# State-space mixer: moving the cosine product of the scans from VectorE to GpSimd

## The chip, the cores and the metric

The kernel runs on one core of a Trainium2 chip. The metric is the device time of one execution in microseconds (us); the time of a kernel is the median of its runs. Only one stage of the program is touched, some 129 us of 4284.

## What is computed, cut to what matters

The program runs two transformer-like blocks on 256 tokens of 2048 features. The second block has a mixer with two halves, a depthwise convolution of 31 taps (1024 channels) and a diagonal state-space model (1024 channels, in 64 groups of 16 channels with 64 complex states each):

```
bu = jnp.einsum("blgh,gph->blgp", uf.astype(jnp.complex64), b_bar)
a = jnp.broadcast_to(lam_bar, bu.shape)
_, states = lax.associative_scan(combine, (a, bu), axis=1)
y = jnp.real(jnp.einsum("blgp,ghp->blgh", states, c))
y = y + d.astype(F32).reshape(SSM_GROUPS, SSM_GROUP) * uf
```

The kernel splits the complex rate into its modulus, which is scanned, and its phase. It turns the inputs back by the phase of each time step, scans the real and the imaginary part with the real modulus as rate, and turns the result forward again. The turns are products with tables of cosines and sines over states and time, which an earlier stage has left in DRAM (`trig_saved`).

## The kernel before, in words

The stage is `local_mixers_stage` (line 1793), called by `second_block`. The 1024 channels go in HT = 8 groups of 128, numbered 0 to 7; a group has 512 complex states, held as four quarters of 128 partitions with a real and an imaginary part of T = 256 steps each, 2048 float32 values on each partition. Each engine has its own written-out program in the block, a loop over the groups f, and semaphores tie them together:

- SyncE (line 1816) loads the cosine and sine table of a group into one of two slots of `trig`; from group 2 on it waits until both output products of group f - 2 are done.
- TensorE (line 1857) makes for each group, in this order: `taps` (the convolution, 124 small matmuls with diagonal weights), `inputs(f + 1)` (16 matmuls: the B product of the next group into PSUM, once VectorE's two products of group f have read the PSUM banks), `fold` (4 matmuls that add the two halves of the convolution), and `outputs(f - 1)` (32 matmuls: the C product, from `oc` and `os` of the group before). `outputs` waits for both products and signals `y`.
- ScalarE (line 1832) builds the diagonal weights of the taps two groups ahead (31 activations, line 1840), gathers the convolution's sums and adds the bias.
- VectorE (line 1915) does for each group: `p1` and `p2` (lines 1933 and 1934: the B product in PSUM by cosine and by sine), two additions into `bt` (lines 1936 and 1937, both operands in SBUF), eight scans into `v` (line 1944), `skip(f - 1)` (line 1919: the C product of the group before, plus D times the input; it waits for `y`), and `oc` (line 1949: `v` by cosine).
- GpSimd (line 1824) makes one product for each group: `os` (line 1829: `v` by sine). It waits for VectorE's `oc` of the same group, and for `y` of the group before, because `os` has one buffer.

There is one `v`: before the scans of group f, VectorE waits (line 1940) until GpSimd has read `v` of group f - 1. The stage ends with `skip(7)`; the next stage begins with a Gelu over the whole result (line 1958), for which ScalarE waits on the end of the block.

Two helpers stand in rows below for what they show of the engines: `make_lo` (line 207) is a VectorE subtraction with both operands in SBUF, used by all linear stages, and `sum_tiles` (lines 647 and 650) is a chain of GpSimd products and sums that runs beside the linear stage behind the mixer.

Of the kernel before, what the change touches and what calls it, by code (L numbers as in the profile page):

```python
# [27 lines left out]
ALU = mybir.AluOpType  # L28
# [3 lines left out]
P = 128  # L32
T = 256
# [12 lines left out]
HT = HY // P  # L46
# [41 lines left out]
def spread(ap, axis, n):  # L88

    v = ap.unsqueeze(axis)  # L90
    shape = list(v.shape)
    shape[axis] = n
    return v.broadcast_to(shape)
# [1699 lines left out]
def local_mixers_stage(core, s5, proj, conv):  # L1793
# [4 lines left out]
    s = {n: core.sem(f"mix_{n}") for n in ("glu", "first_diag", "diag", "conv", "gathered", "folded", "convolved", "bu", "turned",  # L1798
                                           "rotated", "scanned", "out_c", "out_s", "y", "skip")}
    trig_landed = [core.sem(f"mix_trig_landed{n}") for n in range(2)]  # L1800
    pad = CONV31 - 1
    FOUR, HALF_P = 4, P // 2
    halves = [slice(a * HALF_P, (a + 1) * HALF_P) for a in range(2)]
    with ExitStack() as own:
        sb = lambda name, shape: own.enter_context(nc.sbuf_tensor(f"mix_{name}", shape, F32))
# [1 line left out]
        diag, unit = sb("diag", [P, 2, CONV31, HALF_P]), sb("unit", [P, HALF_P])  # L1807
        both = sb("both", [P, 2, T])
        trig = sb("trig", [P, 2, FOUR, 2, T])
        p1, p2, bt, v = (sb(n, [P, FOUR, 2, T]) for n in ("p1", "p2", "bt", "v"))  # L1810
        oc, os = sb("oc", [P, FOUR, 2, T]), sb("os", [P, FOUR, 2, T])
        sin = lambda f: spread(trig[:, f % 2, :, 0, :], 2, 2)
        cos = lambda f: spread(trig[:, f % 2, :, 1, :], 2, 2)
        with nc.Block() as block:
            @block.sync
            def _(sp):
                for f in range(HT):
                    if f >= 2:
                        sp.wait_ge(s["out_c"], f - 1)
                        sp.wait_ge(s["out_s"], f - 1)  # L1820
                    sp.dma_start(trig[:, f % 2], core.trig_saved[f]).then_inc(trig_landed[f % 2], 16)

            @block.gpsimd
            def _(pool):
                for f in range(HT):
                    pool.wait_ge(s["out_c"], f + 1)
                    if f:
                        pool.wait_ge(s["y"], f)
                    pool.tensor_tensor(os[:], v[:], sin(f), ALU.mult).then_inc(s["out_s"], 1)

            @block.scalar
            def _(act):
# [81 lines left out]
            @block.vector  # L1914
            def _(dve):
                def skip(f):
                    dve.wait_ge(s["y"], f + 1)
                    u = proj[:, 2 * HT + f, :]
                    dve.scalar_tensor_tensor(u, u, core.prm["ssm_d"][:, f:f + 1], ps[:, 4, 0:T],
                                             ALU.mult, ALU.add).then_inc(s["skip"], 1)  # L1920

                dve.memset(c[:, :, 0:pad], 0.0)
                dve.tensor_tensor(c[:, :, pad:], proj[:, 0:HT, :], proj[:, HT:2 * HT, :], ALU.mult).then_inc(s["glu"], 1)
                dve.tensor_tensor(unit[:], core.cst["ident"][:, 0:HALF_P], core.cst["ident"][:, HALF_P:], ALU.add).then_inc(
                    s["first_diag"], 1)
                dve.wait_ge(s["first_diag"], 1)
                dve.tensor_tensor(diag[:, 0], spread(unit[:], 1, CONV31), spread(core.prm["conv_w"][:, 0:CONV31], 2, HALF_P),
                                  ALU.mult).then_inc(s["first_diag"], 1)
                bu = ps[:, 0:FOUR, :].rearrange("p q (a t) -> p q a t", a=2)
                for f in range(HT):  # L1930
                    dve.wait_ge(s["bu"], f + 1)
                    dve.wait_ge(trig_landed[f % 2], 16 * (f // 2 + 1))
                    dve.tensor_tensor(p1[:], bu, cos(f), ALU.mult)
                    dve.tensor_tensor(p2[:], bu, sin(f), ALU.mult).then_inc(s["turned"], 1)
                    dve.wait_ge(s["turned"], f + 1)
                    dve.tensor_tensor(bt[:, :, 0, :], p1[:, :, 0, :], p2[:, :, 1, :], ALU.add)
                    dve.tensor_tensor(bt[:, :, 1, :], p1[:, :, 1, :], p2[:, :, 0, :], ALU.subtract).then_inc(s["rotated"], 1)
                    dve.wait_ge(s["rotated"], f + 1)
                    if f:
                        dve.wait_ge(s["out_s"], f)  # L1940
                    for q in range(FOUR):
                        rate = s5.r[:, FOUR * f + q:FOUR * f + q + 1].broadcast_to([P, T])
                        for a in range(2):
                            ins = dve.tensor_tensor_scan(v[:, q, a, :], rate, bt[:, q, a, :], 0.0, ALU.mult, ALU.add)
                    ins.then_inc(s["scanned"], 1)
                    dve.wait_ge(s["scanned"], f + 1)
                    if f:
                        skip(f - 1)
                    dve.tensor_tensor(oc[:], v[:], cos(f), ALU.mult).then_inc(s["out_c"], 1)
                skip(HT - 1)  # L1950


# [451 lines left out]
def second_block(core, out):  # L2404
# [7 lines left out]
    with ExitStack() as mixers:  # L2412
# [17 lines left out]
        with scans:  # L2430
            local_mixers_stage(core, s5, proj, conv)
# [218 lines left out]
```

## Time and profile before

| | us |
|---|---|
| median of 3 runs (4276.46 to 4289.01) | 4280.64 |
| the profiled execution | 4285.37 |
| its span, first to last instruction | 4283.6 |
| mean granted TensorE clock of the span | 0.958 |
| the mixer stage, 1905.8 to 2035.0 us of the span | 129.2 |

Over the whole span TensorE is busy 91%, VectorE 66%, ScalarE 48% and GpSimd 5%. The page's shares are averages over many stages; the change touches one of them, so that stage is read by itself: by its busy times, then by the order in which VectorE's and GpSimd's instructions start and end. In a timeline row the first number is the start in us from the span's beginning, the second the time from the start of the first to the end of the last of the instructions merged in it, and brackets at the end give idle time ahead of it and what ended it. In a row of a view that groups instructions, the numbers behind the bar are total us and mean ns of one.

### The profile page before, as it was taken

To read this page: it belongs to the slowest core of one execution; us is meant where nothing else is said; L and a number is where in the kernel's file an instruction comes from. 1 tells how busy PE (TensorE), PEld (TensorE's weight loads), DVE (VectorE), ACT (ScalarE), POOL (GpSimd) and SP (SyncE) were. 2 spreads that over 40 slices of the span, in tenths; PEclk is the share of its full clock that TensorE was granted. 3 is DMA by queue.
4 is the path that set the end of the run, shared out by engine and by line. 5 is a ranking of instruction groups with operands and counts; after the bars stand their busy time and mean duration, and the time that the engine had idled before them with its cause. 6 is when DMAs were issued, how large, how long until landed. Compare 5 with 4: busy or idle time off the path is not lost. (4 is left out here: it accounts for less than half of the span.)

```text
span 4283.6 us, 66352 instructions
## 1 busy us (share of the span) xinstructions
PE 3877.2 (91%) x22156; PEld 3171.7 (74%) x22156; DVE 2815.2 (66%) x5280; ACT 2064.3 (48%) x3828; POOL 203.6 (5%) x242
## 2 busy tenths in 40 slices
PE   6699968778999999887699998998799999999998
PEld 0467744567888888774588877877688888888887
DVE  0553435777888667679686557687966666666667
ACT  0442330235666555455455434444955555555554
POOL 3011100000000000103100000000000000000000
PEclk9899979988999999998899999999999999999999
DMA  9686720034766666441255535555066665666665
GB/s 340 230 302 248 264 92 0 1 106 152 214 214 211 190 188 189 153 150 60 99 177 185 180 110 167 168 184 184 5 200 205 203 203 186 188 189 187 190 189 159
DMA packets 199380, 735.10 MB, mean 172 GB/s; under 512 B 22903, under 2 KB 22936, under 8 KB 197400
## 3 DMA queue, kind: packets, MB, share of 16 engines
q1 hardware_dynamic: 173992, 639.97, 47.6%
q0 software_dynamic: 25200, 92.64, 5.9%
q8 instruction: 116, 1.90, 0.2%
q14 instruction: 72, 0.59, 0.1%
HBM read 715.74 MB, written 16.78 MB: 171 GB/s over the span
## 5 line engine op out<-in xcount | busy, mean ns | idle before, releaser
L207 DVE TENSOR_TENSOR weights_lo<-ring,weights_hi 128x512 fp32r<-128x512 f32 x2240 | 1528.0, 695 | 978.1 <-ACT weights_hi L200 962.5
L200 ACT ACTIVATE weights_hi<-ring 128x512 fp32r<-128x512 f32 x2240 | 1396.4, 630 | 1373.9 <-PE ps L846 1308.4
L846 PE MATMUL ps<-expert_parts,weights_hi 128*128 128x512 f32 x4224 | 1466.9, 395 | 34.3 <-DVE weights_lo L207 26.8
L846 PE MATMUL ps<-expert_parts,weights_lo 128*128 128x256 f32 x4224 | 1142.6, 281 | 0.0
L846 PEld LDWEIGHTS ps<-expert_parts,weights_hi 128*128 128x128 f32 x4224 | 780.7, 189 | 205.2 <-issue 36.4
L846 PEld LDWEIGHTS ps<-expert_parts,weights_lo 128*128 128x128 f32 x4224 | 797.7, 189 | 20.4
L846 PE MATMUL ps<-mlp_parts,weights_hi 128*128 128x512 f32 x1024 | 354.0, 394 | 16.7 <-PEq L604 15.8
L846 PE MATMUL ps<-hidden,weights_hi 128*128 128x512 f32 x1024 | 351.5, 392 | 0.6 <-DVE weights_lo L207 0.6
L846 PE MATMUL ps<-mlp_parts,weights_lo 128*128 128x256 f32 x1024 | 277.4, 281 | 0.0
L846 PE MATMUL ps<-h_parts,weights_hi 128*128 128x512 f32 x704 | 266.1, 406 | 11.8 <-DVE weights_lo L207 11.8
L846 PE MATMUL ps<-hidden,weights_lo 128*128 128x256 f32 x1024 | 276.3, 280 | 0.0
L846 PEld LDWEIGHTS ps<-mlp_parts,weights_hi 128*128 128x128 f32 x1024 | 189.1, 189 | 55.5 <-issue 17.7
L846 PEld LDWEIGHTS ps<-hidden,weights_hi 128*128 128x128 f32 x1024 | 187.8, 188 | 38.4 <-DVE weights_lo L207 0.9
L846 PEld LDWEIGHTS ps<-mlp_parts,weights_lo 128*128 128x128 f32 x1024 | 193.8, 189 | 5.3
L377 PE MATMUL ps<-ada_ring,silu_c 128*32 128x512 f32 x768 | 148.9, 625 | 53.0 <-DMA ada_ring<-in_w_ada 52.9
L846 PEld LDWEIGHTS ps<-hidden,weights_lo 128*128 128x128 f32 x1024 | 192.5, 188 | 5.4
L846 PE MATMUL ps<-h_parts,weights_lo 128*128 128x256 f32 x704 | 193.2, 283 | 0.0
L846 PEld LDWEIGHTS ps<-h_parts,weights_hi 128*128 128x128 f32 x704 | 133.3, 190 | 75.1 <-issue 45.0
L846 PE MATMUL ps<-att_parts,weights_hi 128*128 128x512 f32 x512 | 176.1, 393 | 3.9 <-PEq L677 2.4
L846 PE MATMUL ps<-in_parts,weights_hi 128*128 128x512 f32 x384 | 136.7, 401 | 15.8 <-DVE weights_lo L207 8.5
L846 PEld LDWEIGHTS ps<-h_parts,weights_lo 128*128 128x128 f32 x704 | 133.5, 190 | 8.8
L846 PE MATMUL ps<-att_parts,weights_lo 128*128 128x256 f32 x512 | 138.1, 280 | 0.0
(460 smaller groups left out, 4972.7 us busy)
## 6 DMA issues: line engine op xcount, KB each, us to landing
ring<-in_w_mlp SPq DMA_DIRECT2D x256, 512.0 KB, 3.7
ring<-in_w_u SPq DMA_DIRECT2D x256, 512.0 KB, 4.1
ring<-in_w_v_tab SPq DMA_DIRECT2D x256, 512.0 KB, 3.7
ada_ring<-in_w_ada POOLq DMA_DIRECT2D x124, 512.0 KB, 6.5
ring<-in_w_mix SPq DMA_DIRECT2D x88, 512.0 KB, 5.6
ada_ring<-in_w_ada SPq DMA_DIRECT2D x68, 512.0 KB, 5.2
ring<-in_w_out SPq DMA_DIRECT2D x64, 512.0 KB, 3.7
ring<-in_w_in SPq DMA_DIRECT2D x48, 512.0 KB, 4.0
```

Source lines behind the costliest of these rows:

```text
L200: act.activation(core.hi[:, g % SLOTS], core.ring[:, slot, at:at + QUARTER], ACT.Copy).then_inc(core.rounded, 1)
L207: dve.tensor_tensor(core.lo[:, g % SLOTS], core.ring[:, slot, at:at + QUARTER], core.hi[:, g % SLOTS].bitcast(F32), ALU.subtract).then_inc ...
L377: mm = pe.matmul(self.core.ps[32 * j:32 * j + 32, self.bank(part), :], self.cond[:, k, :], self.ring[:, slot, (j % 2) * BANK:(j % 2 + 1) * ...
L846: mm = pe.matmul(out, part[:, g % SLOTS, k, :], moving, start=at == 0 and part is core.hi, stop=last and part is core.hi)
```

## The change

GpSimd makes both output products, `os` and behind it `oc`, for the groups 0 to 6; VectorE makes `oc` of group 7 alone. `v` gets a second buffer. GpSimd starts when the scans are done and no longer waits for VectorE's `oc`. VectorE's wait ahead of the scans is now for both products of group f - 2. SyncE's waits and TensorE's are as before; the events that they wait for are signalled by another engine.

```diff
@@ -1807,7 +1807,8 @@
-        p1, p2, bt, v = (sb(n, [P, FOUR, 2, T]) for n in ("p1", "p2", "bt", "v"))
+        p1, p2, bt = (sb(n, [P, FOUR, 2, T]) for n in ("p1", "p2", "bt"))
+        v = sb("v", [P, 2, FOUR, 2, T])
@@ -1823,10 +1824,12 @@
             @block.gpsimd
             def _(pool):
                 for f in range(HT):
-                    pool.wait_ge(s["out_c"], f + 1)
+                    pool.wait_ge(s["scanned"], f + 1)
                     if f:
                         pool.wait_ge(s["y"], f)
-                    pool.tensor_tensor(os[:], v[:], sin(f), ALU.mult).then_inc(s["out_s"], 1)
+                    pool.tensor_tensor(os[:], v[:, f % 2], sin(f), ALU.mult).then_inc(s["out_s"], 1)
+                    if f < HT - 1:
+                        pool.tensor_tensor(oc[:], v[:, f % 2], cos(f), ALU.mult).then_inc(s["out_c"], 1)
@@ -1936,17 +1939,18 @@
                     dve.wait_ge(s["rotated"], f + 1)
-                    if f:
-                        dve.wait_ge(s["out_s"], f)
+                    if f >= 2:
+                        dve.wait_ge(s["out_s"], f - 1)
+                        dve.wait_ge(s["out_c"], f - 1)
                     for q in range(FOUR):
                         rate = s5.r[:, FOUR * f + q:FOUR * f + q + 1].broadcast_to([P, T])
                         for a in range(2):
-                            ins = dve.tensor_tensor_scan(v[:, q, a, :], rate, bt[:, q, a, :], 0.0, ALU.mult, ALU.add)
+                            ins = dve.tensor_tensor_scan(v[:, f % 2, q, a, :], rate, bt[:, q, a, :], 0.0, ALU.mult, ALU.add)
                     ins.then_inc(s["scanned"], 1)
-                    dve.wait_ge(s["scanned"], f + 1)
                     if f:
                         skip(f - 1)
-                    dve.tensor_tensor(oc[:], v[:], cos(f), ALU.mult).then_inc(s["out_c"], 1)
+                dve.wait_ge(s["scanned"], HT)
+                dve.tensor_tensor(oc[:], v[:, (HT - 1) % 2], cos(HT - 1), ALU.mult).then_inc(s["out_c"], 1)
                 skip(HT - 1)
```

## Rows read from the trace of the kernel before

**Rows 1.** Busy time of each engine in the mixer stage, granted clock, DMA share, GB/s.

```profile
1905.80:2035.00 129.20, 97.14 (x1408) 57.80 (x1408) 118.91 (x116) 79.99 (x234) 36.32 (x8) 0.85 0.18 67
```

**Rows 2.** Timeline of VectorE, one period of a group in mid-stage.

```profile
1951.79 0.48 DVE L1919 SCALAR_TENSOR_TENSOR proj<-proj,params,ps 128x256 f32<-128x256 f32 x1
1952.19 2.28 DVE L1949 TENSOR_TENSOR mix_oc<-mix_v,mix_trig 128x2048 f32<-128x2048 f32 x1
1954.39 2.28 DVE L1933 TENSOR_TENSOR mix_p<-ps,mix_trig 128x2048 f32<-128x2048 f32 x1
1956.59 2.28 DVE L1934 TENSOR_TENSOR mix_p<-ps,mix_trig 128x2048 f32<-128x2048 f32 x1
1958.90 1.25 DVE L1936 TENSOR_TENSOR mix_bt<-mix_p 128x1024 f32<-128x1024 f32 x1
1960.07 1.21 DVE L1937 TENSOR_TENSOR mix_bt<-mix_p 128x1024 f32<-128x1024 f32 x1
1961.32 4.77 DVE L1944 TENSOR_TENSOR_SCAN mix_v<-s_r,mix_bt 128x256 f32<-128x256 f32 x8
```

**Rows 3.** Timeline of GpSimd, its products of groups 0 and 2.

```profile
1924.75 4.55 POOL L1829 TENSOR_TENSOR mix_os<-mix_v,mix_trig 128x2048 f32<-128x2048 f32 x1 [109.52 <-DVE mix_oc L1949]
...
1954.55 4.52 POOL L1829 TENSOR_TENSOR mix_os<-mix_v,mix_trig 128x2048 f32<-128x2048 f32 x1 [9.82 <-DVE mix_oc L1949]
```

**Rows 4.** Timeline of VectorE, from the scans of group 0 to the first `skip`.

```profile
1917.57 4.77 DVE L1944 TENSOR_TENSOR_SCAN mix_v<-s_r,mix_bt 128x256 f32<-128x256 f32 x8
1922.37 2.29 DVE L1949 TENSOR_TENSOR mix_oc<-mix_v,mix_trig 128x2048 f32<-128x2048 f32 x1
...
1930.31 1.21 DVE L1937 TENSOR_TENSOR mix_bt<-mix_p 128x1024 f32<-128x1024 f32 x1
1931.56 4.77 DVE L1944 TENSOR_TENSOR_SCAN mix_v<-s_r,mix_bt 128x256 f32<-128x256 f32 x8
1937.39 0.48 DVE L1919 SCALAR_TENSOR_TENSOR proj<-proj,params,ps 128x256 f32<-128x256 f32 x1 [1.07 <-PE ps L1878]
```

**Rows 5.** A later stage: GpSimd's sums of squares beside VectorE's splits (timelines, groups of instructions).

```profile
2111.02 7.01 POOL L647 TENSOR_TENSOR mem_squares<-mem 128x4096 f32<-128x4096 f32 x1 [80.21 <-DMA mem<-in_mem]
...
2111.83 11.70 DVE L207 TENSOR_TENSOR weights_lo<-ring,weights_hi 128x512 fp32r<-128x512 f32 x2 [0.76 <-ACT weights_hi L200]
...
2118.50 5.02 DVE L207 TENSOR_TENSOR weights_lo<-ring,weights_hi 128x512 fp32r<-128x512 f32 x1
...
L650 POOL TENSOR_TENSOR mem_squares<-mem_squares 128x2048 f32<-128x2048 f32 x1 | 4.9, 4866 | 0.1
...
L207 DVE TENSOR_TENSOR weights_lo<-ring,weights_hi 128x512 fp32r<-128x512 f32 x2240 | 1528.0, 695 | 978.1 <-ACT weights_hi L200 962.5
```

**Rows 6.** Timelines at the stage's end: groups 6 and 7 on three engines.

```profile
2011.96 4.55 POOL L1829 TENSOR_TENSOR mix_os<-mix_v,mix_trig 128x2048 f32<-128x2048 f32 x1 [9.81 <-DVE mix_oc L1949]
...
2017.51 1.21 DVE L1937 TENSOR_TENSOR mix_bt<-mix_p 128x1024 f32<-128x1024 f32 x1
2018.76 4.77 DVE L1944 TENSOR_TENSOR_SCAN mix_v<-s_r,mix_bt 128x256 f32<-128x256 f32 x8
...
2026.32 4.49 POOL L1829 TENSOR_TENSOR mix_os<-mix_v,mix_trig 128x2048 f32<-128x2048 f32 x1 [9.81 <-DVE mix_oc L1949]
...
2030.95 1.08 PE L1878 MATMUL ps<-mix_oc,s_cc 128*32 128x256 f32 x8 [12.37 <-POOL mix_os L1829]
```

**Rows 7.** TensorE at the lower clock: busy times of 3 us of taps; timeline of group 3.

```profile
1911.00:1914.00 3.00, 3.00 (x32) 1.93 (x35) 3.00 (x2) 3.00 (x10) 0.00 (x0) 0.50 0.47 197
...
1958.92 2.09 PE L1864 MATMUL ps<-proj,s_b 32*128 32x256 f32 x16 [3.64 <-DVE mix_p L1934]
1960.95 1.12 PE L1901 MATMUL ps<-mix_both,mix_unit 128*64 128x256 f32 x4
1962.00 1.08 PE L1878 MATMUL ps<-mix_oc,s_cc 128*32 128x256 f32 x8
...
1964.56 0.99 PE L1878 MATMUL ps<-mix_oc,s_cc 128*32 128x256 f32 x8
```

**Rows 8.** DMA issues of the stage: engine, operation, count, KB each, median us to landing.

```profile
mix_trig<-trig_saved SPq DMA_DIRECT2D x8, 1024.0 KB, 4.8
```

## Prediction

> **What bounds the stage now.** I read the busy times first. In the 129.20 us of the mixer VectorE is busy 118.91, TensorE 97.14, ScalarE 79.99 and GpSimd 36.32 [rows 1], so VectorE is the engine to follow. Its timeline shows a period without a gap: `skip`, `oc`, `p1`, `p2`, two additions, eight scans [rows 2]. Let S(f) be the end of the scans of group f: S(0) = 1917.57 + 4.77 = 1922.34, S(1) = 1936.33 [rows 4], S(3) = 1961.32 + 4.77 = 1966.09 [rows 2], S(7) = 2023.53 [rows 6]. From S(3) to S(7) a period is 57.44 / 4 = 14.36 us. `oc` holds VectorE for 2.20 us of it, start to start. Taking it away looks like 2.2 us saved for each of seven groups. The question is what GpSimd's second product costs.
>
> **What the two engines do to each other.** GpSimd's product takes 4.5 us and runs beside `p1` and `p2`, which keep their 2.28 [rows 2, 3]; each of these reads one operand from PSUM and one from SBUF. The first addition is where the product's end falls. It and the second addition read two SBUF operands. In group 1 GpSimd ends at 1929.30 [rows 3] and the second addition starts at 1930.31 [rows 4]; in group 3 the ends are 1959.07 and 1960.07 [rows 2, 3], in group 7 2016.51 and 2017.51 [rows 6]: 1.01, 1.00 and 1.00 us. Whatever the overlap, the addition finishes a fixed time behind GpSimd's end. A later stage shows the same without doubt. VectorE's split, also with both operands in SBUF, is 0.695 us on average. While GpSimd squares from 2111.02 to 2118.03, a split that starts at 2111.83 lasts until its follower starts at 2118.50; that one, beside the next GpSimd sum (4.87 us), takes 5.02 [rows 5]. So a VectorE instruction with two SBUF operands and a GpSimd product exclude one another, and whoever comes second waits for the other's end. GpSimd also gets in between two VectorE instructions that stand back to back, as here.
>
> This agrees with the Trainium skill, SBUF — State Buffer, section "Who interferes with whom": a VectorE instruction with two SBUF inputs contends with a GpSimd instruction that reads SBUF, and the later one fully blocks. As worded, a blocked addition would begin only at the release and the next would follow a whole 1.17 us (its start-to-start) behind it; the rows give 1.00, some start-up being hidden. By the wording the sum below would be about 1 us larger (6 x 0.17).
>
> **The change, step by step.**
>
> *VectorE's `oc`, groups 0 to 6: removed.* 2.20 us each.
>
> *GpSimd's start: moved forward.* It waits for the scans instead of `oc`. It started 0.08 us behind `oc` (1952.19 + 2.28 = 1954.47, start 1954.55) [rows 2, 3], so I put `os` at S + 0.08 and its end at S + 4.63.
>
> *GpSimd's `oc`: added.* Same size as `os`: 4.5 us, and a gap between the two of 0 to 0.1; it ends at S + 9.16. Nothing else is in GpSimd's queue in this stage.
>
> *What it meets.* Without `oc`, VectorE has `skip` at S + 0.03, `p1` 0.40 later, `p2` 2.20 later, the first addition 2.31 later [rows 2]: at S + 4.94. By then `oc` has been running on GpSimd for 0.3 us, so the addition stands until S + 9.16. The second addition starts 1.01 later, the scans 1.25 later, and end 4.77 later [rows 2]: S(f + 1) = S(f) + 16.2. The period grows from 14.36 to 16.2 us. Scans beside GpSimd are in no row. They need no price here: GpSimd is done when they start, and begins again when they end. Were they to overlap, each costs between nothing and the rest of a product.
>
> *Group 1* has no `skip` ahead. `p1` follows the scans at 1922.37, and the first addition comes at 1922.37 + 2.20 + 2.31 = 1926.88, when `os` (until 1926.97) is still running. Whoever goes first at that point, one product and one addition follow: S(1) is 1938.3 to 1938.5, against 1936.33, so +2.1.
>
> *Waits that go.* The first `skip` stood 1.07 us for TensorE, until 1937.39 [rows 4]. With S(1) at 1938.4 that wait is covered: -1.07. The wait for `v` is free on both sides: two buffers, product f - 2 long done.
>
> *Groups 2 to 7:* 6 x (16.2 - 14.36) = +11.0.
>
> *The end.* Before, TensorE began `outputs(7)` 7.42 us behind S(7) (2030.95 - 2023.53) [rows 6]. Now `os` starts at S + 0.08, VectorE's `oc` wants to start at S + 0.43 and is shut out until S + 4.6, ends some 2.15 later, and TensorE starts 0.14 behind it, as it did behind `os`: S + 6.9. -0.5.
>
> *What is covered.* The table's load waits for both products, thus S + 9.2 instead of behind the old `os`, and lands 4.8 us later [rows 8], at S + 14; `p1` of that group comes at S + 16.6. If the cover of 2.6 us went, each late us would be a us of period. TensorE's outputs begin at S + 9.2 and take 3.5 us at the lower clock (1962.00 to 1965.55) [rows 7]; `y` is there at S + 12.8, ahead of `skip` and of GpSimd's next `os` at S + 16.2. ScalarE needs 79.99 / 8 = 10 us a group [rows 1]. The second `v` costs space alone.
>
> **Sum:** 2.1 - 1.07 + 11.0 - 0.5 = +11.6 us. Bounds: with GpSimd's fixed parts overlapped the period may be 16.0, with a gap of 0.1 and the slower end of its rows 16.35, so +10.4 to +12.5. The profiled execution has 4285.37 us (span 4283.6) and would have 4296.9. It lies 4.7 above the median of the runs shown; on the median of 4280.64 the sum is 4292.2 us, 0.27% more.
>
> **Rivals.**
>
> *1. No exclusion worth the name: faster.* Then the period is 0.40 + 2.20 + 2.31 + 1.17 + 1.25 + 4.80 = 12.1 us [rows 2, 4]. The first `skip` would still wait until 1937.39, as ScalarE and TensorE set that point [rows 4]; S(2) = 1949.5, S(7) = 2010.1, 13.4 earlier, and without exclusion `outputs(7)` starts at S + 4.7, 2.7 earlier: -16.1 us, 4264.5. For it: `p1` and `p2` run undisturbed. Against it: three hand-overs at 1.00 us and the stretched splits. 0.06.
>
> *2. VectorE wins the hand-over between GpSimd's two products: slower.* If `oc` on GpSimd really takes hold 0.3 us later than I assume, the first addition goes ahead, `oc` runs from S + 6.1 to S + 10.5 in between, the second addition behind it: scans at S + 11.65, period 16.4. The sum becomes 2.0 - 1.07 + 6 x 2.06 - 0.5 = +12.8, 4293.4: just over 0.3%. It decides only from that 0.3 us on. 0.12.
>
> *3. TensorE stays at the lower clock and becomes the bound: slower.* At a granted clock of 0.50, the 1.2 GHz level, 32 taps take 3.0 us, so 124 take 11.6; inputs 2.1, fold 1.1, outputs 3.5 [rows 7]: 18.3 to 19 a group, over 16.2. Then 6 x 2.5 more, about +27, 4307. It needs the low level through whole groups. TensorE will idle for 2 to 3 us twice a group, ahead of inputs and ahead of outputs; an idle of 3.64 went before the low rows [rows 7]. Against: the stage's mean was 0.85 with idle stretches of that size already in it [rows 1]. 0.05.
>
> **Numbers.** A measurement of this kernel tells about 0.3% (12.8 us) from no change; the runs shown lie 12.5 us apart. The main case (0.73) has +11.6, so it falls within 0.3% somewhat more often than over it: 0.43 to 0.30. Rival 2 is split evenly, rival 3 is slower, rival 1 faster, and 0.04 is left for what I have not seen. In all: faster 0.07, same 0.50, slower 0.43. The range takes the bounds of the main case and rival 2, widened by some 5 to 6 us for the runs' scatter: 4284 to 4301; rivals 1 and 3 lie outside.
>
> **What would show it.** Right: `L1936` at about 5.4 us mean instead of 1.27, starting some 0.3 us behind the start of GpSimd's second product; `L1937`'s start 1.0 us behind that product's end; scans 16.2 us apart; VectorE's last `oc` some 6.3 us long; `L1933`, `L1934` and the scans unchanged. Wrong: additions of 1.2 us beside running products (rival 1), a long `L1937` or scans longer than 4.77 (another order), `skip` or GpSimd waiting for `L1878` (rival 3), `p1` waiting for the table.

## Result and the profile after

The changed kernel takes 4295.92 us (median of 9 runs, 4288.13 to 4301.15), the kernel before 4282.85 us (9 runs, 4276.46 to 4289.01). The ratio is 1.003 with a 95% interval of 1.002 to 1.0041: slower, by 0.2 to 0.4%. The difference of the medians is 13.1 us, 0.31%; forecast were 11.6 us, 0.27%. The prediction called 0.3% the least difference that a measurement of this kernel can tell from none: the forecast stood just inside it, the medians stand just outside, and the interval holds both.

The busy times of the changed kernel, in the mixer stage (from VectorE's first clearing to the start of its last `skip`) and in the stretch behind it up to the group norm's first VectorE instruction:

```profile
1907.79:2047.34 139.55, 99.06 (x1408) 58.83 (x1408) 135.16 (x108) 80.36 (x233) 68.57 (x15) 0.84 0.17 62
2047.34:2087.41 40.07, 30.34 (x145) 25.98 (x146) 19.68 (x36) 25.52 (x40) 0.00 (x0) 0.81 0.33 105
```

By the same marks in the kernel before:

```profile
1905.90:2034.23 128.33, 97.06 (x1408) 57.70 (x1408) 118.43 (x115) 79.98 (x233) 36.32 (x8) 0.85 0.18 67
2034.23:2073.05 38.82, 29.09 (x145) 25.23 (x146) 19.94 (x36) 25.81 (x40) 0.00 (x0) 0.87 0.35 109
```

So 11.22 of the 13.7 us by which the two profiled spans differ (4297.3 against 4283.6) lie in the stage and 1.25 behind it. The rest lies ahead of the stage (1.89 us later) and far behind it (0.66 us shorter), where the program is the same.

VectorE (the third of the busy times) is "busier" by 17 us in the stage, although seven instructions of 2.28 us were taken from it. That is the first thing to read here: an instruction that has started and stands counts as busy. One period in mid-stage, VectorE and then GpSimd, answering to [rows 2] and [rows 3]:

```profile
1956.23 0.45 DVE L1922 SCALAR_TENSOR_TENSOR proj<-proj,params,ps 128x256 f32<-128x256 f32 x1
1956.61 2.28 DVE L1936 TENSOR_TENSOR mix_p<-ps,mix_trig 128x2048 f32<-128x2048 f32 x1
1958.81 2.28 DVE L1937 TENSOR_TENSOR mix_p<-ps,mix_trig 128x2048 f32<-128x2048 f32 x1
1961.12 5.36 DVE L1939 TENSOR_TENSOR mix_bt<-mix_p 128x1024 f32<-128x1024 f32 x1
1966.40 1.21 DVE L1940 TENSOR_TENSOR mix_bt<-mix_p 128x1024 f32<-128x1024 f32 x1
1967.65 4.77 DVE L1948 TENSOR_TENSOR_SCAN mix_v<-s_r,mix_bt 128x256 f32<-128x256 f32 x8
...
1956.39 4.53 POOL L1830 TENSOR_TENSOR mix_os<-mix_v,mix_trig 128x2048 f32<-128x2048 f32 x1 [7.09 <-DVE mix_v L1948]
1960.88 4.52 POOL L1832 TENSOR_TENSOR mix_oc<-mix_v,mix_trig 128x2048 f32<-128x2048 f32 x1
```

The first addition (line 1939, which was line 1936 before; the second, line 1940, was 1937) starts 0.24 us behind the start of GpSimd's second product and lasts 5.36 us where it was 1.25. The second addition starts at 1966.40, 1.00 us behind that product's end at 1965.40. No row of VectorE has a bracket: it waits for no semaphore, and the view of waits shows nothing of this stop. It stands in the length of an instruction alone.

Group 1, which has no `skip`, has the other order. Below are VectorE's two additions, and then GpSimd's two products, the second of which came between the additions:

```profile
1928.61 1.31 DVE L1939 TENSOR_TENSOR mix_bt<-mix_p 128x1024 f32<-128x1024 f32 x1
1929.85 5.52 DVE L1940 TENSOR_TENSOR mix_bt<-mix_p 128x1024 f32<-128x1024 f32 x1
...
1924.28 4.56 POOL L1830 TENSOR_TENSOR mix_os<-mix_v,mix_trig 128x2048 f32<-128x2048 f32 x1 [111.16 <-DVE mix_v L1948]
1928.81 5.48 POOL L1832 TENSOR_TENSOR mix_oc<-mix_v,mix_trig 128x2048 f32<-128x2048 f32 x1
```

The first addition started 0.2 us ahead of GpSimd's second product, waited for the first product's end (1928.84) and went ahead; the product stood (5.48 instead of 4.52 us); then the second addition stood for it. GpSimd got in between two back-to-back VectorE instructions.

The end of the stage, VectorE and then GpSimd, answering to [rows 6]:

```profile
2037.11 6.43 DVE L1953 TENSOR_TENSOR mix_oc<-mix_v,mix_trig 128x2048 f32<-128x2048 f32 x1
2047.34 0.48 DVE L1922 SCALAR_TENSOR_TENSOR proj<-proj,params,ps 128x256 f32<-128x256 f32 x1 [3.80 <-PE ps L1881]
...
2036.90 4.50 POOL L1830 TENSOR_TENSOR mix_os<-mix_v,mix_trig 128x2048 f32<-128x2048 f32 x1 [7.10 <-DVE mix_v L1948]
```

VectorE's one product of group 7 starts 0.21 us behind GpSimd's and ends 2.14 us behind its end: the two follow one another instead of running side by side.

### The profile page after: what moved, and what is told of

Read it like the earlier page. It is cut to its first block and busy times, and to the rows that moved or that the text cites. A ratio compares the mean times of both kernels' runs of the same rounds, so it can differ in the third digit from the quotient of the medians.

```text
span 4297.3 us, 66344 instructions
## 1 busy us (share of the span) xinstructions
PE 3882.5 (90%) x22156; PEld 3172.9 (74%) x22156; DVE 2830.1 (66%) x5273; ACT 2065.2 (48%) x3828; POOL 235.9 (5%) x249
```

## Experiments

The theory: a VectorE instruction with two SBUF operands and a GpSimd instruction that reads SBUF exclude one another. Rivals: GpSimd slows VectorE whatever the operands; the scans take no part in it; the longer serial chain (scans, two products on GpSimd, outputs, `skip`) sets the period; the period without VectorE's product is long for another reason. All diffs are against the changed kernel, except the last, which is against the kernel with three slots; they show the lines that matter, with `...` for lines left out, and leave out where buffers and semaphores are declared. "In place" means that a result is written where an operand was read. Stage lengths are by the marks used above (139.55 us for the changed kernel, 128.33 for the kernel before).

**GpSimd's second product left out.**

```diff
+                pool.memset(oc[:], 0.0).then_inc(s["cleared"], 1)
+                pool.wait_ge(s["cleared"], 1)
...
-                        pool.tensor_tensor(oc[:], v[:, f % 2], cos(f), ALU.mult).then_inc(s["out_c"], 1)
+                        pool.memset(fill[:, f:f + 1], 0.0).then_inc(s["out_c"], 1)
```

> The changed kernel without GpSimd's cosine product of groups 0 to 6: its buffer is cleared once, and one tiny fill signals in its place, so that part of the output products is left out. Theory: GpSimd is done at S + 4.7, ahead of the additions at S + 4.9, so nothing stands: additions 1.2 us, period 12.0 to 12.5, span 13 to 17 us under the kernel before. That is what taking the product off VectorE is worth by itself. Rival D (VectorE's period without its product is longer for another reason, for instance the wait for the products of group f - 2 or for the tables): period over 13.

Measured: 4268.34 us in one run; span 4266.6, 17.0 below the kernel before; stage 113.86 us. The two additions of group 3 and its scans, and GpSimd's product beside them:

```profile
1952.70 1.23 DVE L1942 TENSOR_TENSOR mix_bt<-mix_p 128x1024 f32<-128x1024 f32 x1
1953.84 1.22 DVE L1943 TENSOR_TENSOR mix_bt<-mix_p 128x1024 f32<-128x1024 f32 x1
1955.10 4.77 DVE L1951 TENSOR_TENSOR_SCAN mix_v<-s_r,mix_bt 128x256 f32<-128x256 f32 x8
...
1947.98 4.56 POOL L1833 TENSOR_TENSOR mix_os<-mix_v,mix_trig 128x2048 f32<-128x2048 f32 x1 [7.44 <-DVE mix_v L1951]
```

GpSimd's product ends at 1952.54, ahead of the addition, and nothing stands. The scans start 11.97 us apart (1943.13 and 1955.10): that is VectorE's own period, near the 12.1 that rival 1 of the prediction had. By these traces taking the product off VectorE is worth 14.5 us of stage (128.33 - 113.86), and doing it on GpSimd costs 25.7 (139.55 - 113.86).

**The second product replaced by a fill that writes and does not read.** As in the run above, `oc` is cleared once ahead of the loop.

```diff
-                        pool.tensor_tensor(oc[:], v[:, f % 2], cos(f), ALU.mult).then_inc(s["out_c"], 1)
+                        pool.memset(fill[:], 0.0).then_inc(s["out_c"], 1)
```

> The changed kernel with GpSimd's cosine product of groups 0 to 6 replaced by a fill of a spare buffer of 4096 values a partition (about 3.6 us by the fill of 3072 values that took 2.68 us), which writes SBUF and reads nothing; that product is left out of the result. It still ends at about S + 8.3, long after the additions want to start, and signals what the product signalled. Theory (the additions stand for GpSimd's reads): additions 1.2 us, period 12.0 to 12.5. Rival A (whatever GpSimd does): first addition about 4.5 us, period about 15.2.

Measured: 4275.07 us in one run, stage 116.81. VectorE's two additions of group 2, a later product, and GpSimd's fill of group 1, which runs beside the additions:

```profile
1943.98 1.23 DVE L1942 TENSOR_TENSOR mix_bt<-mix_p 128x1024 f32<-128x1024 f32 x1
1945.13 1.22 DVE L1943 TENSOR_TENSOR mix_bt<-mix_p 128x1024 f32<-128x1024 f32 x1
...
1965.44 2.29 DVE L1939 TENSOR_TENSOR mix_p<-ps,mix_trig 128x2048 f32<-128x2048 f32 x1 [1.24 <-DMA mix_trig<-trig_saved]
...
1943.68 3.52 POOL L1835 MEMSET mix_fill<- 128x4096 f32 x1
```

Both additions run at full speed inside the fill (until 1947.20). So it is neither GpSimd being at work nor its semaphores that hold VectorE. What the fill lacks are the product's reads and its arithmetic; no run here takes these two apart. The Trainium skill, SBUF — State Buffer, section "Who interferes with whom", puts it down to the reads: the contention is with a GpSimd instruction that reads SBUF, not with one that only writes it; this trace agrees, with 1.22 and 1.23 us beside a fill against 5.36 beside a product. From group 3 on the periods are 12.0 to 13.3 us, in some groups longer than the 12.0 to 12.5 expected, by a cause not expected: `p1` waits for the table (1.24 us here). The fill is also about 1 us shorter than the product, which shortens the serial chain; that rival is left to the runs below, which keep all work.

**One operand of the additions in PSUM.** The product by cosine is written back in place into the PSUM banks that it was read from. All work is kept.

```diff
-                        pe.wait_ge(s["turned"], f)
+                        pe.wait_ge(s["rotated"], f)
...
-                    dve.tensor_tensor(p1[:], bu, cos(f), ALU.mult)
-                    dve.tensor_tensor(p2[:], bu, sin(f), ALU.mult).then_inc(s["turned"], 1)
+                    dve.tensor_tensor(p2[:], bu, sin(f), ALU.mult)
+                    dve.tensor_tensor(bu, bu, cos(f), ALU.mult).then_inc(s["turned"], 1)
...
-                    dve.tensor_tensor(bt[:, :, 0, :], p1[:, :, 0, :], p2[:, :, 1, :], ALU.add)
-                    dve.tensor_tensor(bt[:, :, 1, :], p1[:, :, 1, :], p2[:, :, 0, :], ALU.subtract).then_inc(s["rotated"], 1)
+                    dve.tensor_tensor(bt[:, :, 0, :], bu[:, :, 0, :], p2[:, :, 1, :], ALU.add)
+                    dve.tensor_tensor(bt[:, :, 1, :], bu[:, :, 1, :], p2[:, :, 0, :], ALU.subtract).then_inc(s["rotated"], 1)
```

> The changed kernel, with the cosine product of the inputs written back in place into PSUM, so that each of the two additions reads one operand from PSUM and one from SBUF; all work is kept, and TensorE's next inputs wait for the additions instead of the products. Theory (two SBUF operands on VectorE and a GpSimd product exclude one another, whoever is second waits): the first addition of groups 2 to 7 falls from 5.4 us to 1.2, and the stop moves on to the first scan, whose rate and input are both in SBUF: it stands from S + 7.3 to GpSimd's end at S + 9.1 and lasts some 2.3 us instead of 0.67; the period falls from 16.1 to 13.7-13.9 us, the kernel to 1 to 5 us below the kernel before. Rival A (GpSimd slows VectorE whatever the operands): additions still over 4 us, period 16, 4296. Rival B (scans do not take part in the exclusion): first scan 0.67 us, period 12.0 to 12.5, 13 to 16 us below the kernel before.

Measured: 4280.06 us (10 runs) against 4284.56, ratio to the kernel before 0.9992 (0.9983 to 1.0002), which holds 1: not told apart from the kernel before; stage 124.44. Additions and scans of group 2 and scans of group 4, and GpSimd's second products beside them:

```profile
1939.16 1.23 DVE L1939 TENSOR_TENSOR mix_bt<-ps,mix_p 128x1024 f32<-128x1024 f32 x1
1940.31 1.22 DVE L1940 TENSOR_TENSOR mix_bt<-ps,mix_p 128x1024 f32<-128x1024 f32 x1
1941.56 6.49 DVE L1948 TENSOR_TENSOR_SCAN mix_v<-s_r,mix_bt 128x256 f32<-128x256 f32 x8
...
1970.20 5.33 DVE L1948 TENSOR_TENSOR_SCAN mix_v<-s_r,mix_bt 128x256 f32<-128x256 f32 x8
...
1938.88 4.54 POOL L1832 TENSOR_TENSOR mix_oc<-mix_v,mix_trig 128x2048 f32<-128x2048 f32 x1
...
1966.37 4.54 POOL L1832 TENSOR_TENSOR mix_oc<-mix_v,mix_trig 128x2048 f32<-128x2048 f32 x1
```

The additions no longer stand, though GpSimd's product runs all the while (until 1943.42). The stop has moved on to the scans, whose rate and input are both in SBUF: eight of them take 6.49 us instead of 4.77 and end 4.63 us behind GpSimd's end. In group 4 they start later, with 0.71 us of the product left instead of 1.86, take 5.33 us, and end 4.62 us behind it: again a fixed time. The next scans start at 1955.27, a period of 13.7 us, as expected; over groups 2 to 7 it is 13.7 on average, single ones 12.5 to 14.9, the longest with a wait of 1.14 us for the table. This shows that the operands decide, and that scans take part, which no row of before could tell.

**Additions and scan inputs in PSUM.** The additions too write in place into PSUM and the scans read there, so that no VectorE instruction of groups 0 to 6 that meets a product has two SBUF operands. TensorE's next inputs follow the scans quarter by quarter, behind `outputs` in its order. The two products by cosine and sine are made as in the run above.

```diff
-                        pe.wait_ge(s["turned"], f)
-                    for part in range(2):
-                        for q in range(FOUR):
+                    for q in range(FOUR):
+                        if f:
+                            pe.wait_ge(s["scanned"], FOUR * (f - 1) + q + 1)
+                        for part in range(2):
...
-                    if f + 1 < HT:
-                        inputs(f + 1)
                     fold(f)
                     if f:
                         outputs(f - 1)
+                    if f + 1 < HT:
+                        inputs(f + 1)
...
-                    dve.tensor_tensor(bt[:, :, 0, :], p1[:, :, 0, :], p2[:, :, 1, :], ALU.add)
-                    dve.tensor_tensor(bt[:, :, 1, :], p1[:, :, 1, :], p2[:, :, 0, :], ALU.subtract).then_inc(s["rotated"], 1)
+                    dve.tensor_tensor(bu[:, :, 0, :], bu[:, :, 0, :], p2[:, :, 1, :], ALU.add)
+                    dve.tensor_tensor(bu[:, :, 1, :], bu[:, :, 1, :], p2[:, :, 0, :], ALU.subtract).then_inc(s["rotated"], 1)
...
-                            ins = dve.tensor_tensor_scan(v[:, f % 2, q, a, :], rate, bt[:, q, a, :], 0.0, ALU.mult, ALU.add)
-                    ins.then_inc(s["scanned"], 1)
+                            ins = dve.tensor_tensor_scan(v[:, f % 2, q, a, :], rate, bu[:, q, a, :], 0.0, ALU.mult, ALU.add)
+                        ins.then_inc(s["scanned"], 1)
```

> As the kernel with the product in PSUM, but the additions write in place into PSUM too and the scans read their input there, so that no VectorE instruction beside a GpSimd product has two SBUF operands; TensorE's inputs of the next group wait quarter by quarter for the scans and stand behind the outputs in its order. All work is kept. Theory: additions 1.2 us, scans 0.67, nothing stands for GpSimd; the period is VectorE's own 12.0 us and a refill of some 0.4 us behind the scans, 12.3 to 12.9, where ScalarE's taps weights (12.4 a group) or TensorE's chain may show as the next bound; the kernel 9 to 15 us below the kernel before. Rival A (whatever the operands): period stays at 16, 4296. Rival C (the serial chain scans, products on GpSimd, outputs, skip is what sets 16.1 us): period stays too.

Measured: 4279.93 us (11 runs) against 4284.56, ratio to the kernel before 0.9986 (0.9977 to 0.9995); stage 121.29. VectorE in groups 2 to 4 and in group 6, and GpSimd's second products of groups 1 and 2:

```profile
1945.70 1.23 DVE L1939 TENSOR_TENSOR ps<-ps,mix_p 128x1024 f32<-128x1024 f32 x1
...
1948.10 4.73 DVE L1948 TENSOR_TENSOR_SCAN mix_v<-s_r,ps 128x256 f32<-128x256 f32 x8
...
1954.05 2.29 DVE L1936 TENSOR_TENSOR mix_p<-ps,mix_trig 128x2048 f32<-128x2048 f32 x1 [0.84 <-PE ps L1867]
...
1968.19 2.29 DVE L1936 TENSOR_TENSOR mix_p<-ps,mix_trig 128x2048 f32<-128x2048 f32 x1 [2.11 <-DMA mix_trig<-trig_saved]
...
1994.70 0.48 DVE L1922 SCALAR_TENSOR_TENSOR proj<-proj,params,ps 128x256 f32<-128x256 f32 x1 [1.39 <-PE ps L1881]
...
1944.52 4.55 POOL L1832 TENSOR_TENSOR mix_oc<-mix_v,mix_trig 128x2048 f32<-128x2048 f32 x1
...
1957.42 4.54 POOL L1832 TENSOR_TENSOR mix_oc<-mix_v,mix_trig 128x2048 f32<-128x2048 f32 x1
```

With GpSimd at work until 1949.07, additions take 1.23 us and eight scans 4.73: nothing stands for it any more. The serial chain (scans, two products on GpSimd, outputs, `skip`) is the same as in the changed kernel, and the first three periods are 12.88 us, so it cannot have set 16.1. The later four are 13.5 to 14.2. What VectorE waits for there is the refill of the banks (0.84 us, once 1.43), in groups 4 and 7 the table (2.1 us), and in group 6 `skip` for TensorE's outputs (1.39 us). The time is 4.6 us better than the kernel before, not the 9 to 15 expected: the table and these waits had not been reckoned with.

**VectorE's wait for its own scans put back.** The profile after shows `skip` starting 0.08 us ahead of the end of the scans, where it was 0.03 behind: the change has also removed a wait that the prediction did not price.

```diff
                     ins.then_inc(s["scanned"], 1)
+                    dve.wait_ge(s["scanned"], f + 1)
                     if f:
                         skip(f - 1)
```

> The changed kernel with VectorE's wait for its own scans put back ahead of skip, where the kernel before had it; all work is kept. Theory: that wait is the 0.1 us by which the period came out under the sum (16.10 against 16.2): skip then starts 0.03 us behind the end of the scans instead of 0.08 ahead of it, but as the first addition stands for GpSimd's end, which is counted from the end of the scans, most of that is hidden from group 2 on: period 16.10 to 16.12, all of the difference is in GpSimd's two products following each other with less than no gap (4.51 us start to start where 4.55 to 4.58 was taken). Rival: period 16.2.

Measured: 4294.59 us in one run, stage 139.63 (139.55 without the wait). Scans of groups 3 and 4:

```profile
1963.21 4.77 DVE L1948 TENSOR_TENSOR_SCAN mix_v<-s_r,mix_bt 128x256 f32<-128x256 f32 x8
...
1979.32 4.77 DVE L1948 TENSOR_TENSOR_SCAN mix_v<-s_r,mix_bt 128x256 f32<-128x256 f32 x8
```

The period is 16.11, as without it. The wait costs nothing here: VectorE's first addition starts a little later and stands that much less for GpSimd (5.21 us instead of 5.36 in group 3).

**A third slot for the tables**, on top of the kernel with everything in PSUM (`p1` and `bt` are gone there, so there is room).

```diff
-        trig = sb("trig", [P, 2, FOUR, 2, T])
+        trig = sb("trig", [P, 3, FOUR, 2, T])
...
-                    if f >= 2:
-                        sp.wait_ge(s["out_c"], f - 1)
-                        sp.wait_ge(s["out_s"], f - 1)
+                    if f >= 3:
+                        sp.wait_ge(s["out_c"], f - 2)
+                        sp.wait_ge(s["out_s"], f - 2)
```

> The kernel whose products, additions and scan inputs lie in PSUM, with a third slot for the tables, so that a load starts one group earlier. All work is kept. Theory: the two waits of 2.1 us for the table are gone, the period is 12.9 us throughout (VectorE's 12.0 and 0.84 of refill), the stage some 4 us shorter than with two slots, the kernel 8 to 12 us below the kernel before. Rival: the load is not what is late (TensorE or ScalarE comes next), the stage no more than 1 us shorter.

Measured: 4272.27 us (9 runs) against 4284.1, ratio to the kernel before 0.9975 (0.9966 to 0.9985); stage 117.04, 4.25 shorter than with two slots.

```profile
1955.11 4.73 DVE L1948 TENSOR_TENSOR_SCAN mix_v<-s_r,ps 128x256 f32<-128x256 f32 x8
...
1961.06 2.29 DVE L1936 TENSOR_TENSOR mix_p<-ps,mix_trig 128x2048 f32<-128x2048 f32 x1 [0.84 <-PE ps L1867]
...
1967.98 4.73 DVE L1948 TENSOR_TENSOR_SCAN mix_v<-s_r,ps 128x256 f32<-128x256 f32 x8
```

No wait for the table is left, and every period is 12.87 to 12.88 us. The change's own aim, VectorE without the output products of groups 0 to 6, here makes the kernel faster than the kernel before, by 0.15 to 0.34%.

**The two products in halves**, the first half starting on the first two banks.

```diff
-                    mm.then_inc(s["bu"], 1)
+                        if q % 2:
+                            mm.then_inc(s["bu"], 1)
...
-                    dve.wait_ge(s["bu"], f + 1)
...
-                    dve.tensor_tensor(p2[:], bu, sin(f), ALU.mult)
-                    dve.tensor_tensor(bu, bu, cos(f), ALU.mult).then_inc(s["turned"], 1)
+                    for h in range(2):
+                        two = slice(2 * h, 2 * h + 2)
+                        dve.wait_ge(s["bu"], 2 * f + h + 1)
+                        dve.tensor_tensor(p2[:, two], bu[:, two], sin(f)[:, two], ALU.mult)
+                        ins = dve.tensor_tensor(bu[:, two], bu[:, two], cos(f)[:, two], ALU.mult)
+                    ins.then_inc(s["turned"], 1)
```

> As with three slots, and VectorE's two products in two halves each, the first half starting when the first two PSUM banks are filled, while the last scans still run. All work is kept. Theory: the refill of 0.84 us a group goes, two more instructions a group cost 0.06 to 0.1 us each: period 12.2 to 12.5 us, another 2 to 4 us off the stage, the kernel 11 to 15 us below the kernel before. Rival: ScalarE's 12.4 us a group or TensorE's chain holds skip, no gain over three slots.

Measured: 4272.52 us (8 runs), ratio to the kernel before 0.9973 (0.9962 to 0.9983); stage 113.66.

```profile
1950.35 4.73 DVE L1952 TENSOR_TENSOR_SCAN mix_v<-s_r,ps 128x256 f32<-128x256 f32 x8
...
1955.65 1.23 DVE L1939 TENSOR_TENSOR mix_p<-ps,mix_trig 128x1024 f32<-128x1024 f32 x1 [0.20 <-PE ps L1867]
...
1962.71 4.73 DVE L1952 TENSOR_TENSOR_SCAN mix_v<-s_r,ps 128x256 f32<-128x256 f32 x8
```

From group 3 on the refill shrinks to nothing or 0.2 us and periods are 12.1 to 12.4 us (group 2 still waits 1.02 us for the refill and 0.74 in `skip`), and the profiled stage is 3.4 us shorter than with three slots alone. The medians of the two do not show it; the two intervals overlap almost wholly, so whether the halves are worth anything is open.

## Why the prediction was right

The bound, the mechanism and the size were right. By steps, with S(f) as in the prediction, from the two traces (`skip(7)` and the first clearing bound the stage; the scans of groups 0, 1 and 7 of the changed kernel stand below the table):

| step | forecast | measured |
|---|---|---|
| group 1 | +2.1 | 15.98 - 13.99 = +1.99 |
| groups 2 to 7, with the `skip` wait gone | 11.0 - 1.07 = +9.9 | 96.64 - 87.20 = +9.44 |
| from S(7) to the last `skip` | -0.5 | 10.53 - 10.70 = -0.17 |
| up to S(0) | 0 | 16.40 - 16.44 = -0.04 |
| the stage | +11.6 | +11.22 |
| the stretch behind it | 0 | 40.07 - 38.82 = +1.25 |

```profile
1919.43 4.76 DVE L1948 TENSOR_TENSOR_SCAN mix_v<-s_r,mix_bt 128x256 f32<-128x256 f32 x8
...
1935.40 4.77 DVE L1948 TENSOR_TENSOR_SCAN mix_v<-s_r,mix_bt 128x256 f32<-128x256 f32 x8
...
2032.05 4.76 DVE L1948 TENSOR_TENSOR_SCAN mix_v<-s_r,mix_bt 128x256 f32<-128x256 f32 x8
```

- *The sum.* It fits the stage to 0.4 us, in part because its errors point both ways (-0.46 in groups 2 to 7, +0.33 at the end). What the medians' 13.1 us hold beyond the stage's 11.2 comes from no term of the sum (the traces have 1.25 us of it behind the stage, see below). So on which side of 0.3% the result fell was luck; the prediction had it nearly even, 0.50 to 0.43.
- *Period.* 16.2 forecast, 16.10 measured. Its parts in the rows above are 0.08 to GpSimd's start, 9.01 for both products, 1.00, 1.25 and 4.77. The term that was too large is the two products: they follow each other with an overlap of 0.04 us instead of a gap.
- *Which one goes first.* In groups 2 to 7 GpSimd, by 0.21 to 0.24 us (0.3 was forecast). Rival 2's order came in group 1 alone, where the prediction had left it open and priced both ways alike.
- *The end.* `outputs(7)` began where forecast (S + 6.8 against S + 6.9), but from there to the last `skip` it took 3.7 us instead of 3.3. The granted clock was 0.50, the lower level, throughout the last 10.5 us of the stage, and 0.53 on average in the same stretch before. So 0.4 of the 0.6 us that the earlier start gave was lost again.
- *The stretch behind* was put at nothing. There the granted clock was 0.81 on average where it had been 0.87, and the group norm's 16 first matmuls took 5.38 us where they had taken 3.69 (the part ahead of them was 0.44 us shorter). Before, and then after:

```profile
2069.32 3.69 PE L1982 MATMUL ps<-conv,ones 128*128 128x256 f32 x16 [2.94 <-PEq L677]
...
2081.99 5.38 PE L1986 MATMUL ps<-conv,ones 128*128 128x256 f32 x16 [2.94 <-PEq L677]
```

  TensorE's idle time just ahead of them is 2.94 us in both traces. In all seven runs of the experiments they take 5.38 us too, whether the stage is longer or shorter than before; so it does not hang on GpSimd's second product, and why the trace of the kernel before has 3.69 stays open.
- *Covers.* `skip`, GpSimd's wait for `y` and ScalarE did not show, as forecast. (ScalarE's 10 us a group are an average over eight groups, of which six make weights, 10.4 us for these alone; under a period of 16.1 that changed nothing.) The cover of the table was overstated: the prediction's 2.6 us go by the time from issue to landing alone [rows 8]. Where the wait shows, with additions and scan inputs in PSUM, it is 6.2 us from the end of GpSimd's second product of group 2 (1957.42 + 4.54 = 1961.96) to the VectorE instruction that waits (1968.19). In the changed kernel the same stretch, from 1965.40 to `p1` of group 4 at 1972.70, is 7.3 us, so the cover was about 1.1 us; it held.
- *Rival 1* fell on its condition, not on its price: where nothing excludes (the second product left out), the period is 11.97 us and the span 17.0 us lower, against 12.1 and 16.1 forecast. *Rival 3* did not occur: the periods of groups 2 to 7 had mean granted clocks from 0.75 to 1.00, and none was longer than 16.15 us.

## What to carry to other kernels

Before work is moved from VectorE to GpSimd, look at the operands of what VectorE will run beside it: in this kernel, with one operand in PSUM the two engines ran side by side, and with both in SBUF they took turns, so that VectorE stood for what was left of GpSimd's product. The stop is in no list of waits; look for an instruction that is longer than others of its form and ends a fixed time behind a GpSimd instruction. Writing an intermediate back into the PSUM banks that it came from removed the stop without moving any work; what it brought in were waits for the refill of the banks and for the tables, which then had to be seen to.

## What was not expected of the hardware

- VectorE's additions and scans cost the same with an operand, or output, in PSUM: 1.23 us against 1.22 to 1.25 for 1024 values, 4.73 against 4.77 us for eight scans.
- A GpSimd fill of 4096 values (3.5 us) did not disturb VectorE's additions at all (1.22 and 1.23 us), where a product in its place made the first of them 4.1 us longer (5.36 instead of 1.25).
- The scans, with a broadcast column as their rate, count as instructions with two SBUF operands: 6.49 us for eight beside a product that ended 1.86 us behind their start.
